# A 31-tap causal convolution on TensorE: tokens in eight phases by 16 channels in place of four by 32

## The edit

The tokens are sorted into eight phases of 128 and a partition of the convolution holds one of 8 phases and one of 16 channels. The 31 taps then take 5 distances (-4 to 0), and a step has 8 groups of 128 columns. One product on GpSimd makes the matrices of two groups; the ring holds 8 such buffers in place of 10. The table of taps is kept as bf16 and loaded by GpSimd's queue. Each layout change is one store of the step to a scratch in HBM and 8 loads from it. ScalarE's evictions and the activations after the layer norm work on 128 columns in place of 256. In mixer A the same columns are taken in pieces of 512, 256 and 258 in place of 512, 257 and 257.

```diff
-HP = HALO // NP
-TQ = T // NP
+NQ = 8
+TO = T // NQ
+HO = HALO // NQ
+NC16 = CW // 16
...
-DS = list(range(-8, 1))
+DS = list(range(-4, 1))
...
 def _prep_taps(conf_dw_w):
 
-    w = np.asarray(conf_dw_w, np.float32).reshape(31, CW // 32, 32)
-    tab = np.zeros((NP, 32, CW // 32, ND, NP), np.float32)
+    w = np.asarray(conf_dw_w, np.float32).reshape(31, NC16, 16)
+    tab = np.zeros((NQ, 16, NC16, ND, NQ), np.float32)
     for di, d in enumerate(DS):
-        for p in range(NP):
-            for q in range(NP):
-                k = 30 + 4 * d + p - q
+        for p in range(NQ):
+            for q in range(NQ):
+                k = 30 + 8 * d + p - q
                 if 0 <= k <= 30:
                     tab[p, :, :, di, q] = w[k].T
...
+    us_d = nc.dram_tensor("u_way", [NJ, 128, NQ, TO + HO], BF16, kind="Internal").ap()
+    vs_d = nc.dram_tensor("v_way", [NJ, 128, NQ, TO], BF16, kind="Internal").ap()
...
-    dg = [reg(o, 2304, BF16).rearrange("p (d c) -> p d c", d=ND)
-          for o in [O_YA + 2304 * i for i in range(7)] + [O_S + 16896 + 2304 * i for i in range(3)]]
+    scr = reg(O_P + 1888, 64)
+
+    dg = [reg(o, 2560, BF16).rearrange("p (i d c) -> p i d c", i=2, d=ND)
+          for o in [O_YA + 2560 * i for i in range(6)] + [O_S + 16896 + 2560 * i for i in range(2)]]
     NDG = len(dg)
...
-    tab = reg(O_S + 32736, 32 * ND * NP * 4).rearrange("p (g e) -> p g e", g=32)
+    tab = reg(O_S + 31680, NC16 * ND * NQ * 2, BF16).rearrange("p (g e) -> p g e", g=32)
...
-    A3 = [(slice(0, 2), main, 0, 512), (slice(2, 3), slice(HP - 1, TP), 512, TQ + 1), (slice(3, 4), slice(HP - 1, TP), 513 + TQ, TQ + 1)]
+    A3 = [(slice(0, 4), main, 0, 512), (slice(4, 6), main, 512, 256), (slice(6, 8), slice(HO - 1, TO + HO), 768, 258)]
...
         def conv_b(j):
-            e.wait_ge(d_up[j % 4], 256 * (j // 4 + 1))
-            for g in range(4):
-                i = 4 * j + g
-                e.wait_ge(s_diag, i + 1)
-                if j and g % 2 == 0:
-                    e.wait_ge(cv_act, 4 * (j - 1) + g + 2)
+            e.wait_ge(d_up[j % 4], 128 * (j // 4 + 1))
+            for g in range(8):
+                i = 4 * j + g // 2
+                if g % 2 == 0:
+                    e.wait_ge(s_diag, i + 1)
+                if j and g % 4 == 0:
+                    e.wait_ge(cv_act, 8 * (j - 1) + g + 4)
                 w = dg[i % NDG]
-                r = mm(e, bank[6 + g // 2][:, TQ * (g % 2):TQ * (g % 2 + 1)],
-                       [(w[:, di, :], up[:, j % 4, g, HP + d:HP + d + TQ]) for di, d in enumerate(DS)])
-                if g % 2:
+                r = mm(e, bank[6 + g // 4][:, TO * (g % 4):TO * (g % 4 + 1)],
+                       [(w[:, g % 2, di, :], up[:, j % 4, g, HO + d:HO + d + TO]) for di, d in enumerate(DS)])
+                if g % 4 == 3:
                     r.then_inc(cv_full, 1)
...
+        e.dma_start(out=tab, in_=tab_d.rearrange("p (g e) -> p g e", g=32)).then_inc(d_tab, 16)
+
+        mk3 = mask.unsqueeze(1).to_broadcast([128, 2 * ND * NQ, 16])
 
         def diag(i):
             if i >= NDG:
                 q = i - NDG
                 e.wait_ge(cv_full, 2 * (q // 4) + q % 4 // 2 + 1)
-            e.tensor_tensor(out=dg[i % NDG].rearrange("p d (q c) -> p (d q) c", q=NP), in0=mk3,
-                            in1=tab[:, i, :].unsqueeze(2).to_broadcast([128, ND * NP, 32]), op=ALU.mult).then_inc(s_diag, 1)
+            e.tensor_tensor(out=dg[i % NDG].rearrange("p i d (q c) -> p (i d q) c", q=NQ), in0=mk3,
+                            in1=tab[:, i, :].unsqueeze(2).to_broadcast([128, 2 * ND * NQ, 16]), op=ALU.mult).then_inc(s_diag, 1)
...
         def evict_b(j):
-            for g in range(4):
-                i = 4 * j + g
-                e.wait_ge(cv_full, 2 * j + g // 2 + 1)
-                e.activation(out=vpre[:, j, g, :], in_=bank[6 + g // 2][:, TQ * (g % 2):TQ * (g % 2 + 1)], func=AF.Identity,
+            for g in range(8):
+                i = 8 * j + g
+                e.wait_ge(cv_full, 2 * j + g // 4 + 1)
+                e.activation(out=vpre[:, j, g, :], in_=bank[6 + g // 4][:, TO * (g % 4):TO * (g % 4 + 1)], func=AF.Identity,
                              bias=prm[:, P_DWB + i:P_DWB + i + 1]).then_inc(cv_act, 1)
-            e.wait_ge(cv_act, 4 * j + 4)
+            e.wait_ge(cv_act, 8 * j + 8)
...
         def zsilu(j):
             e.wait_ge(z_add, j + 1)
             if j >= 4:
-                e.wait_ge(d_vt[j % 4], 256 * (j // 4))
-            for g in range(4):
-                i = 4 * j + g
+                e.wait_ge(d_vs, 16 * (j - 3))
+            for g in range(8):
+                i = 8 * j + g
...
-        e.wait_ge(d_w[6], 16)
-        e.dma_start(out=tab, in_=tab_d.rearrange("p (g e) -> p g e", g=32)).then_inc(d_tab, 16)
-
-        e.wait_ge(x_ss, 2)
+
+        e.wait_ge(s_mask, 10)
+        for q in range(NQ):
+            e.dma_start(out=bones[16 * q:16 * q + 16, 16 * q:16 * q + 16], in_=ones[16 * q:16 * q + 16, 0:16]).then_inc(d_bn, 16)
+
         for j in range(NJ):
             e.wait_ge(u_msk, j + 1)
+            e.dma_start(out=us_d[j], in_=u8[:, j % 4, :, :]).then_inc(d_us, 16)
+            e.wait_ge(d_us, 16 * (j + 1))
+            if j == 0:
+                e.wait_ge(x_ss, 2)
             if j >= 4:
                 e.wait_ge(cv_full, 2 * (j - 3))
-            for q in range(NP):
-                for g in range(4):
-                    e.dma_start(out=up[32 * q:32 * q + 32, j % 4, g, :], in_=u[32 * g:32 * g + 32, j % 4, q, :]).then_inc(d_up[j % 4], 16)
+            for q in range(NQ):
+                e.dma_start(out=up[16 * q:16 * q + 16, j % 4, :, :],
+                            in_=us_d[j, :, q, :].rearrange("(g c) t -> c g t", c=16)).then_inc(d_up[j % 4], 16)
 
         for j in range(NJ):
-            e.wait_ge(z_v, 4 * j + 4)
-            for q in range(NP):
-                for g in range(4):
-                    e.dma_start(out=vTq[32 * g:32 * g + 32, j, q, :], in_=vq[32 * q:32 * q + 32, j % 4, g, :]).then_inc(d_vt[j % 4], 16)
+            e.wait_ge(z_v, 8 * j + 8)
+            e.dma_start(out=vs_d[j], in_=vq[:, j % 4, :, :]).then_inc(d_vs, 16)
+            e.wait_ge(d_vs, 16 * (j + 1))
+            for g in range(8):
+                e.dma_start(out=vTq[16 * g:16 * g + 16, j, :, :],
+                            in_=vs_d[j, :, g, :].rearrange("(q c) t -> c q t", c=16)).then_inc(d_vt[j % 4], 16)
```

More of the change, by code:

```diff
@@ L105, in _prep_weights @@
     return wflat.reshape(128, WTOT)
-P_BV, P_BG, P_CA, P_DWB, P_LNG, P_LNB, P_BPW, P_G = 0, 8, 16, 40, 72, 104, 136, 152
+P_BV, P_BG, P_CA, P_DWB, P_LNG, P_LNB, P_BPW, P_G = 0, 8, 16, 40, 104, 168, 232, 248
 P_HM = P_G + 64
@@ L117, in _ph @@
 def _ph(v):
-    return np.tile(np.asarray(v, np.float32).reshape(CW // 32, 32).T, (NP, 1))
+    return np.tile(np.asarray(v, np.float32).reshape(NC16, 16).T, (NQ, 1))
 def _prep_prm(conv_a_w, b_glu, conf_dw_b, conf_ln_g, conf_ln_b, b_pw_b, gains):
@@ L126, in _prep_prm @@
     prm[:, P_CA:P_CA + 24] = conv_a_w.reshape(3, 8, 128).transpose(2, 1, 0).reshape(128, 24)
-    prm[:, P_DWB:P_DWB + 32] = _ph(conf_dw_b)
-    prm[:, P_LNG:P_LNG + 32] = _ph(conf_ln_g)
-    prm[:, P_LNB:P_LNB + 32] = _ph(conf_ln_b)
+    prm[:, P_DWB:P_DWB + 64] = _ph(conf_dw_b)
+    prm[:, P_LNG:P_LNG + 64] = _ph(conf_ln_g)
+    prm[:, P_LNB:P_LNB + 64] = _ph(conf_ln_b)
     prm[:, P_BPW:P_BPW + 16] = _fm(b_pw_b, 16)
@@ L227, in build @@
     xg = reg(O_NT, 16 * TE * 2, BF16).rearrange("p (k q t) -> p k q t", k=16, q=NP)
+    xg8 = reg(O_NT, 16 * TE * 2, BF16).rearrange("p (k q t) -> p k q t", k=16, q=NQ)
     yaT = reg(O_YA, 16384, BF16).rearrange("p (k t) -> p k t", k=8)
-    vpre = reg(O_VP, 32768).rearrange("p (j g t) -> p j g t", j=8, g=4)
+    vpre = reg(O_VP, 32768).rearrange("p (j g t) -> p j g t", j=8, g=8)
     vT = reg(O_VP, 16384, BF16).rearrange("p (k t) -> p k t", k=8)
-    vTq = reg(O_VP, 16384, BF16).rearrange("p (k q t) -> p k q t", k=8, q=NP)
+    vTq = reg(O_VP, 16384, BF16).rearrange("p (k q t) -> p k q t", k=8, q=NQ)
     mT = reg(O_M, 32768, BF16).rearrange("p (k t) -> p k t", k=16)
@@ L247, in build @@
     rq = reg(O_P + 6720, TE * 4).rearrange("p (q t) -> p q t", q=NP)
-    maskf = reg(O_P + 2496, 128)
-    bones = reg(O_P + 1184, 512)
-    mask = reg(O_S + 43104, 64, BF16)
+    rq8 = reg(O_P + 6720, TE * 4).rearrange("p (q t) -> p q t", q=NQ)
+    maskf = reg(O_P + 2496, 64)
+    bones = reg(O_P + 1376, 512)
+    mask = reg(O_S + 43104, 32, BF16)
     u = reg(O_S, 8448, BF16).rearrange("p (j q t) -> p j q t", j=4, q=NP)
-    up = reg(O_S + 8448, 8448, BF16).rearrange("p (j g t) -> p j g t", j=4, g=4)
+    u8 = reg(O_S, 8448, BF16).rearrange("p (j q t) -> p j q t", j=4, q=NQ)
+    up = reg(O_S + 8448, 8448, BF16).rearrange("p (j g t) -> p j g t", j=4, g=8)
     xacc = [reg(O_S + 8448 + 4224 * i, 4224).rearrange("p (k t) -> p k t", k=4) for i in range(2)]
@@ L262, in build @@
     sg = [reg(O_S + 27456 + 1056 * i, 1056) for i in range(4)]
```

(98 more changed lines are left out.)

8 lines of the change are left out of this document (3 added, 5 removed).

## The computation

```python
def causal_depthwise_conv(u, w):          # out[t] = sum_k w[k] * u[t - (K-1) + k]
    ...
n = rmsnorm(h, g_mix[i])
proj = jnp.einsum("bsd,dc->bsc", n, w_in[i])              # 2048 -> 9216
a_h, a_b, a_c, glu_v, glu_g, gate_a, gate_b = jnp.split(proj, cuts, axis=-1)
y_a = a_b * causal_depthwise_conv(a_c * a_h, conv_a_w[i]) # 3 taps
y_a = jnp.einsum("bsc,cd->bsd", y_a, w_out_a[i])
u = (glu_v + bv) * jax.nn.sigmoid(glu_g + bg)             # 1024 channels
v = causal_depthwise_conv(u, conf_dw_w[i]) + conf_dw_b[i] # 31 taps
v = jax.nn.silu(layernorm(v, conf_ln_g[i], conf_ln_b[i]))
y_b = jnp.einsum("bsc,cd->bsd", v, w_pw_b[i]) + b_pw_b[i]
m = jax.nn.sigmoid(gate_a) * y_a + jax.nn.sigmoid(gate_b) * y_b
h = h + jnp.einsum("bsd,de->bse", m, w_o[i])
# then SwiGLU (2048 -> 5632 -> 2048), a gated per-layer input, a final norm
```

## Where the time went without the edit

| | |
|---|---|
| time, median of 3 runs | 1859.02 us (1858.75 to 1886.89) |
| the profiled execution: its own time | 1857.69 us |
| its span, slowest core | 1856.1 us (cores 1850.9 to 1856.1) |
| granted TensorE clock, mean of the cores | 0.995 to 0.997 |
| TensorE (PE) busy | 1824.9 us, 98% |
| VectorE / ScalarE / GpSimd busy | 34% / 19% / 29% |
| mean DMA rate of the core | 89 GB/s |

### One profiled run, no edit

The page is one execution under the profiler, slowest core; times in us unless marked ns, Lnnn a source line. Parts: engine busy times, 40 slices in busy tenths (PEclk is TensorE's granted clock), DMA queues, the critical chain, the costliest instruction groups (busy, mean ns, idle before and its releaser), DMA issues.

```text
span 1856.1 us, 26188 instructions; the slowest of 8 cores (1850.9 to 1856.1 us)
## 1 busy us (share of the span) xinstructions
PE 1824.9 (98%) x9574; PEld 947.6 (51%) x9574; DVE 637.2 (34%) x979; ACT 352.0 (19%) x610; POOL 535.1 (29%) x564
## 2 busy tenths in 40 slices
PE   7899999999999999999999999999999999999997
PEld 5788666544444444444444444444444444444566
DVE  4522355422222222135213321422232132224786
ACT  4523002111111113320000000000000000026555
POOL 1477512112211224441221122112102211237433
PEclk9999999999999999999999999999999999999999
DMA  8754544533444349776345333533543453430513
GB/s 194 160 96 81 86 77 92 94 68 69 79 87 85 69 80 193 148 124 122 52 88 91 66 71 69 100 60 68 103 69 59 89 90 53 86 69 12 92 69 114
DMA packets 60397, 165.81 MB, mean 89 GB/s; under 512 B 8944, under 2 KB 23408, under 8 KB 60272
## 3 DMA queue, kind: packets, MB, share of 16 engines
q0 software_dynamic: 36720, 133.71, 42.0%
q1 hardware_dynamic: 22736, 29.64, 5.3%
q10 hardware_dynamic: 816, 0.79, 0.1%
HBM read 285.14 MB, written 8.39 MB: 158 GB/s over the span
## 4 chain that ended last, share of the span: by engine, by line
PE 95%; DMA 2%; DVE 1%; issue 1%; ACT 0%; SPq 0%; POOL 0%; POOLq 0%; DVEq 0%; ACTq 0%
PE bank L400 65%; PE bank L625 16%; PE bank L604 6%; PE bank L679 5%; PE bank L437 2%; DMA big<-x_ph 2%; DMA big<-wflat 1%; DVE big L1362 0%; SPq L1426 0%; DVE big L1147 0%; DVE bank L1353 0%; DVE bank L1367 0%; ACT big L1083 0%; DVE big L1151 0%; DVE big L1367 0%
## 5 line engine op out<-in xcount | busy, mean ns | idle before, releaser
L400 PE MATMUL bank<-big 128*128 128x512 bf16 (+4 forms) x6292 | 1240.7, 357 | 1.1 <-DVE big L1147 1.1
L400 PEld LDWEIGHTS bank<-big 128*128 128x128 bf16 x6292 | 618.4, 98 | 599.3 <-issue 2.5
L625 PE MATMUL bank<-big 128*128 128x512 bf16 x1408 | 318.3, 379 | 0.0
L739 POOL DMA_DIRECT2D big<-wflat x253 | 139.6, 558 | 366.2 <-PE bank L400 304.1
L848 POOL TENSOR_TENSOR big<-big 128x512 f32<-128x512 f32 x88 | 111.0, 1261 | 445.5 <-ACT big L1051 445.5
L625 PEld LDWEIGHTS bank<-big 128*128 128x128 bf16 x1408 | 137.7, 98 | 166.2
L1051 ACT ACTIVATE big<-big 128x512 f32<-128x512 f32 x88 | 55.4, 630 | 785.7 <-DVE big L1332 785.6
L1344 DVE TENSOR_TENSOR big<-big,bank 128x512 f32<-128x512 f32 x192 | 131.8, 687 | 169.3 <-PE bank L400 169.1
L1335 DVE TENSOR_TENSOR big<-bank,big 128x512 bf16<-128x512 f32 x88 | 60.8, 691 | 242.9 <-PE bank L400 232.3
L1332 DVE TENSOR_TENSOR big<-bank,big 128x512 f32<-128x512 f32 x88 | 60.8, 691 | 233.3 <-PE bank L625 233.1
L679 PE MATMUL bank<-big 128*128 128x384 bf16 (+1 forms) x768 | 119.0, 308 | 0.0
(11 more groups left out here) (117 smaller groups left out, 809.0 us busy)
## 6 DMA issues: line engine op xcount, KB each, us to landing
big<-wflat POOLq DMA_DIRECT2D x254, 512.0 KB, 6.8
big<-x_ph SPq DMA_DIRECT2D x16, 528.0 KB, 14.2
big<-x_res SPq DMA_DIRECT2D x16, 512.0 KB, 5.2
out<-big SPq DMA_DIRECT2D x8, 768.0 KB, 3.7
big<-big SPq DMA_DIRECT2D x128, 16.5 KB, 3.6
big<-big SPq DMA_DIRECT2D x128, 16.0 KB, 3.1
out<-big SPq DMA_DIRECT2D x2, 512.0 KB, 3.2
out<-big ACTq DMA_DIRECT2D x3, 256.0 KB, 4.4
```

The lines of the kernel that those rows point to most:

```text
L400: r = e.matmul(out, lhsT=l, rhs=rh, start=(i == 0), stop=(i == n - 1))
L625: r = e.matmul(bank[tt][:, :], lhsT=w[:, kc, :], rhs=hg(kc)[:, half[tt]], start=(kc == 0), stop=(kc == 15))
L739: e.dma_start(out=slots[SLOT_OF[i]], in_=w_d[:, i * SLOT:(i + 1) * SLOT]).then_inc(d_w[SLOT_OF[i]], 16)
```

## On the chip

Change in run time: -0.26%.

| | before | after |
|---|---|---|
| time, median of 10 runs each | 1858.73 us | 1853.82 us |
| ratio to before, 95% interval | | 0.9974 [0.9963, 0.9985] |
| the profiled execution: its own time | 1857.69 us | 1852.84 us |
| its span, slowest core (core 5 both times) | 1856.1 us | 1851.3 us |
| spans of the four faster cores | 1850.9 to 1851.5 us | 1841.4 to 1842.9 us |

The medians include a few runs of either kernel that were disturbed at a lower clock; the ratio leaves them out. The change is faster by 4.9 us, 0.26%. The spans by core say more: in each pair of neighbouring cores one core lags, by about 4 us before and by 9 us after. The faster cores gained 9 us, the slower ones 4, and the slowest core is the time. In the trace of after, TensorE of the lagging cores had waited 4.7 to 6.5 us for ScalarE in one place near the start, that of the others 2.3 to 3.0.

The account below looks back on a forecast made before the run. TensorE was taken to bound the kernel, the chain of waits being 95% PE. From 1859 us, 13 us of convolution matmul time was taken off and 4 us of waits added: about 1850 us, range 1842 to 1862.

Parts of the forecast that it names:

- no change beyond 2%: Whole kernel: within 2% 0.90, faster 0.04, slower 0.06; over 2% would need 37 us, more than the whole convolution.
- 4 us of waits: TensorE's new waits in the convolution: 3 us idling at the last step plus about 1 us between the paired steps.
- the price of the matmuls: Convolution on TensorE: 288 matmuls of 256 columns, 32.5 us, become 320 of 128 at 60 ns, 19.3 us; 13 us saved.
- The other side: Convolution: if weight loads of 98 ns cannot overlap, its matmuls take 31.4 us; with 5 us of new waits, about 1863 us.
- the wait for the way through HBM: Layout change before the convolution: two transfers in series, one of 16.5 KB 2.3 us, hidden by 14 us; only first steps exposed.
- The charge of 3 us for the last step: Last step's convolution: with the shorter ring, all four matrix products wait for the sixth step's eviction; 3 us of PE idling.
- The charge of 1 us between paired steps: Convolution's 64 evictions of 128 columns on ScalarE: hidden but for about 1 us between the paired steps.
- The risk for the slower side: Small HBM packets hold up the weight loads, making the kernel over 2% slower; chance 0.06.

## Afterwards

### Why the prediction was right, and where its waits were misplaced

Forecast were 1850 us, 1842 to 1862, and no change beyond 2%; measured 1853.8 us, 4.9 us faster in place of 8.7. The main cause of the outcome: the new matmuls save about 13 us, and on four of the eight cores more than half of that is given back because the step's layout, now a store to HBM and loads behind it, shares the DMA engines with weight loads. With those loads moved out of the way at two points, and the arithmetic unchanged, the kernel took 1846.3 us, 7.5 less.

The forecast charged 4 us of waits; on the slowest core 5.2, 1.5, 1.4 and 0.6 us came, as told below. That the time lay within 4 us of the forecast bears out the price of the matmuls, not the account of the waits.

The price of the matmuls was right. The forecast drew a line through 256 and 512 columns to 60 ns for 128. Undisturbed, 40 of them take 2.26 us from the first to what follows, 56 ns each, where 36 of 256 columns had taken 3.9 us, 109 ns each (a piece of 64 projections and 36 convolution matmuls of 11.14 us, less 7.20 us for the 64). 288 x 109 less 320 x 56 ns is 13.4 us; 13 were forecast. The Trainium skill, "TensorE: Matmul & The Clock Gate", section "Wait — 56ns, not 53.3ns?", gives 55.6 ns from start to start for back-to-back matmuls of 128 columns at full clock; the trace agrees (56 ns, here with a weight load for each matmul).

The other side, weight loads of 98 ns that cannot overlap one another, did not come: they still show 98 ns each, and the matmuls, each with its own load, follow one another every 56 ns. Here the duration of a weight load in the profile was not the time that it added.

The step that failed is the wait for the way through HBM: the forecast sized each of its two transfers by a copy of 2.3 us, found only the first blocks of 128 channels (steps) exposed, and charged nothing. Step 1 was exposed, as said. The store alone took what the row says (2.1 us by the median), but the eight loads behind it took some 4 us to issue and 6.0 by the median of all steps to land, an estimated 12 us in all, which leaves little of the 14 us that were counted on. On the slowest core step 1's loads went out 7.7 us after its store, where 2.2 us is usual, and the convolution could start only 20 us after the store's issue. TensorE stood for 5.2 us, and the lower granted clock behind the pause (0.50) cost 1.5 us more. When the weight loads were held until step 1's layout had landed, both went on all cores. The slower cores alone are hit because their values are late against GpSimd's loads: on core 5, the slowest, step 1's store left at 88.1 us, behind the first weight loads at 84.0; on core 4, a fast one, the stores of steps 0 and 1 left at 74.4 and 80.8 us, ahead of the first weight loads at 82.6.

The charge of 3 us for the last step was right in place and wrong in cause. The forecast had TensorE wait, before the convolution of step 7, for the four matrices that depend on step 5's eviction; it waited 1.4 us on the slowest core and 2.9 us on the fast ones for step 7's layout, again beside weight loads. When both groups of loads were put off, the first behind step 1's layout and these behind the products, that wait went too; 1.5 us of waiting for the last product then showed on every core. So the matrices cost half of what was charged, and only once the layout is in time. On the fast cores the pause had a price that was not forecast either: on core 4 the granted clock behind it was 0.50 from 179.0 to about 182 us, which lost some 1.5 us, while behind the 1.4 us on the slowest core it stayed at 1.00.

The charge of 1 us between paired steps (0 and 1, 5 and 6, where the convolutions run one after the other) was right: 0.6 us at each pair where nothing else held TensorE.

The sum on the slowest core: 13.4 less 5.2, 1.5, 1.4 and 0.6 leaves 4.7 us; its span fell by 4.8. (Its convolution stage began 0.4 us later, and a wait near the end was 0.4 us shorter.) On core 4, 13.4 less 2.9, 1.5 and 1.2, with 0.5 us of waits of before that are gone, a start 0.8 us earlier and the same 0.4 us near the end, leaves 9.5; its span fell by 10.1. With both loads moved, 13.4 less 1.5 and 1.2 leaves 10.7; the longest span fell by 11.7 (1856.1 to 1844.4), of which 0.7 us is an earlier start of the stage and 0.4 us the wait near the end. The median fell by 12.8; the last 1 us of that is the difference between the median of the runs and the traced executions.

The risk for the slower side was that small packets hold up the weight loads. It was the other way about: no core's TensorE waited for a weight load after the change, and bulk loads held up the small packets. The Trainium skill, "DMA: Bandwidth & Descriptors", section "Queues, rings and completion order", says that each DMA engine takes the queues that have work in turn, packet by packet. That a small transfer on one queue is slowed by bulk on another is an inference from it. The traces agree as far as they go (a store of 264 KB landed in 2.1 us by the median and let its loads go only after 7.7 us with weight loads around it); how the packets were ordered they do not show, nor how much a store waits for the earlier loads of its own queue.

### What to carry to other kernels

Where a relayout becomes two dependent transfers, price it with the bulk loads that are in flight at that moment, from a stretch where the DMA share is near 1, and look at every core: the time is set by the core whose values come last against those loads. Before an exposed wait is cured by moving the work that waits, check what that work releases: here a block's delay of one convolution made GpSimd late for the rest of the stage and gave the gain back, while moving the loads by some 10 us kept it: they then met step 3's trip, which was not wanted for two blocks. A wait named by an engine whose needed work had long ended is a wait for something else that landed at that moment; here the waits for a chain of products came one by one, the wait for a transfer came once.

### What the runs showed of the hardware that was not expected

In the run with the first loads held back and only 8 of the 32 products made, a single store of 264 KB, issued at 101.75 us among nine loads of 512 KB each as the profile counts them (eight of weights and p), released the loads behind it only at 130.19 us, 28 us later, where 2.1 us is the median. The slowest of the eight small loads issued just before it in its own queue took 27.1 us. Taking 55 us of work from GpSimd, which issues the weight loads, made the kernel with the first loads held back slower, 1856.5 against 1850.7 us. A pause of 2.9 us of TensorE was followed by 3 us at a granted clock of 0.50 (core 4 after the change, before step 7), one of 1.4 us at the same place on core 5 by none.
